# RMS-norm sums of squares taken into the last output unit, filler matmuls left out, and the last output unit of a joint MLP cut in two by tokens

## The diff under test

- The sums over features of the squares that are ready are issued inside the last output unit ahead of norms 2, 3 and 4; only the last square's sum is left behind it. Norm 4 adds four squares on VectorE and has TensorE sum the other four, in four buffers of squares.
- Norms 2 and 3 handle their last chunk in two token halves, latent first: gate, square, sum, root, reciprocal, broadcast. They issue no keep_clock matmuls; norm 4 issues one fewer pair ahead.
- Norm 2 makes all latent items first, then the context ones, and the first panel of the joint MLP is multiplied in that order, 256 columns at a time.
- The last output unit of the joint MLP is computed in two token halves (out_halves); norm 3's latent half is finished during the second half's matmuls. The second half of norm 3 is made inside the first products of the latent attention.
- The next panel's low halves are made among the items, behind the reciprocal.
- In the latent attention the copy of a constant table on ScalarE is issued earlier, V scaling moves from VectorE to ScalarE, one high half is issued at another place, the sums of the cq squares stand inside the kv product, and ScalarE's exponential table is loaded by hand behind two roots (one in each mixer).

```diff
...
-         dict(layer=0, which=1, name="norm_mlp", cols=slice(0, TJ), slot=2, adds=7, r_bank=6,
-              items=[(c, w) for c in range(DC) for w in range(2)], sq=[e_sq[:, n, :] for n in range(2)], acc=e_row),
-         dict(layer=1, which=0, name="norm_mix", cols=slice(0, TJ), slot=4, adds=7, r_bank=3,
+         dict(layer=0, which=1, name="norm_mlp", cols=slice(0, TJ), slot=2, adds=6, split=7, r_bank=(6, 7),
               items=[(c, w) for w in range(2) for c in range(DC)], sq=[e_sq[:, n, :] for n in range(2)], acc=e_row),
-         dict(layer=1, which=1, name="norm_mlp", cols=slice(0, T), slot=0, adds=6, r_bank=6,
-              items=[(c, 0) for c in range(DC)], sq=[e_sq[:, n, 0:T] for n in range(2)], acc=e_row[:, 0:T])]
+         dict(layer=1, which=0, name="norm_mix", cols=slice(0, TJ), slot=4, adds=6, split=7, r_bank=(3, 5),
+              items=[(c, w) for w in range(2) for c in range(DC)], sq=[e_sq[:, n, :] for n in range(2)], acc=e_row),
+         dict(layer=1, which=1, name="norm_mlp", cols=slice(0, T), slot=0, adds=4, r_bank=(6,),
+              items=[(c, 0) for c in range(DC)], sq=[e_sq[:, n, who] for who in (slice(0, T), slice(T, TJ))
+                                                     for n in range(2)], acc=e_row[:, 0:T])]
...
-    def b_root(n):
+    def b_root(n, p=0):
         job = NORMS[n]
-        act.wait_ge(b_summed, n + 1)
-        nc.scalar.activation(small[:, 16:16 + job["tiles"]].unsqueeze(2),
-                             psum[:, job["bank"]:job["bank"] + job["tiles"], 0:1], ACT.Sqrt,
+        ts = part_tiles(job, p)
+        act.wait_ge(b_summed, job["n_part"] + p + 1)
+        nc.scalar.activation(small[:, 16 + ts.start:16 + ts.stop].unsqueeze(2),
+                             psum[:, job["bank"] + ts.start:job["bank"] + ts.stop, 0:1], ACT.Sqrt,
...
+                nc.scalar.preload_act_table_set("exp_and_others")
...
                 pos.e += 1
+        act.wait_ge(lat_added, 1)
+        b_square(2, 7, 0)
         act.wait_ge(bank_free, pos.u + 2)
-        b_square(2, 7)
+        b_square(2, 7, 1)
+        for p in range(2):
+            b_root(2, p)
+        b_hi(2, range(DC))
     def high_half(what, k, u):
...
     def latent():
-        unit_of, in_steps, behind = {}, False, []
+        unit_of, in_steps, behind, later = {}, False, [], []
...
                 if (what, k) == ("cq", 0):
-                    hi_next(0, 0, 1, pos.e, SLOT, lambda: b_root(3))
-                    b_hi(3, range(2 * DC))
+                    b_root(3, 0)
+                    b_hi(3, range(0, 4))
+                    act.wait_ge(bank_free, pos.u + 2)
+                    b_square(3, 7, 1)
+                    b_hi(3, range(4, 6))
+                    b_root(3, 1)
+                    hi_next(0, 0, 1, pos.e, SLOT)
+                    b_hi(3, range(6, 2 * DC))
...
-                    act.wait_ge(phase_loaded[3], 16)
-                    tell(sel_made, creg_r[0:64, l_bsel_cols], creg[0:64, l_bsel_cols], ACT.Copy)
...
                                          bias=l_eps[0:64, 1:2]).then_inc(e_rooted, 1)
+                    nc.scalar.preload_act_table_set("exp_and_others")
+                    act.wait_ge(e_row_done, LAT_ROOT["v"])
+                    for t in V_SIDE:
+                        act.wait_ge(v_made, t + 1)
+                        nc.scalar.activation(l_v[:, t, 0:TJ], psum[:, V_SIDE[t], :], ACT.Copy,
+                                             scale=small[:, 24 + 2 * t:25 + 2 * t]).then_inc(v_scaled, 1)
...
-    stage(4, 2, 2, 4, peel=1, lead=lambda: b_root(2), then=lambda: b_hi(2, range(2 * DC)))
+    stage(4, 2, 2, 4, peel=1, lead=lambda: None, then=lambda: b_hi(2, range(DC, 2 * DC)))
...
     stage(4, 2, 1, 2, extra=final_square, peel=4)
-    act.wait_ge(bank_free, pos.u + 2)
-    b_square(3, 7)
+    act.wait_ge(half_added, 1)
+    b_square(3, 7, 0)
...
-    def b_inverse(n):
+    def b_inverse(n, p=0):
         job = NORMS[n]
-        r = small[:, 16:16 + job["tiles"]]
-        dve.wait_ge(b_rooted, n + 1)
+        ts = part_tiles(job, p)
+        r = small[:, 16 + ts.start:16 + ts.stop]
+        dve.wait_ge(b_rooted, job["n_part"] + p + 1)
         step(V.reciprocal(r, r))
-        for t in range(job["tiles"]):
-            V.tensor_scalar(b_diag[:, t, :], ident, r[:, t:t + 1], float(D), ALU.mult,
+        for t in ts:
+            V.tensor_scalar(b_diag[:, t, :], ident, r[:, t - ts.start:t - ts.start + 1], float(D), ALU.mult,
...
-    def b_apply(n):
+    def b_apply(n, among={}):
...
         for i in range(0, count + 2, 2):
+            for job in among.get(i, ()):
+                job()
...
                     b_add(2, k - 10)
-                gated_unit(k % 8, pos.u % 2, pos.e + 1, pos.u, 0, 2, True)
+                if k == 15:
+                    dve.wait_ge(gemm_done, pos.e + 1)
+                    for w, (s, n) in enumerate(((lat_added, 1), (bank_free, 1))):
+                        xs = x[:, 7, who_cols(w)]
+                        V.scalar_tensor_tensor(xs, psum[:, pos.u % 2, who_cols(w)], mod(0, 2, 7, w), xs, ALU.mult,
+                                               ALU.add).then_inc(s, n)
+                    freed(pos.u)
+                else:
+                    gated_unit(k % 8, pos.u % 2, pos.e + 1, pos.u, 0, 2, True)
...
                 pos.e += 1
-        b_add(2, 6)
     def relu2(bank, e, u, dst, fs, gn, two=False):
...
                 b_add(3, k - 2)
+            if final and k == 7:
+                dve.wait_ge(half_done, 1)
+                V.scalar_tensor_tensor(x[:, 7, 0:T], psum[:, 6, 0:T], mod(0, 5, 7, 0), x[:, 7, 0:T], ALU.mult,
+                                       ALU.add).then_inc(half_added, 1)
+                return
...
         stage(4, 2, 1, 2, evac_out, peel=4 if final else 0)
-        if final:
-            b_add(3, 6)
     def mlp_latent():
...
     def latent():
...
-        norm_begin(3)
+        def second_half():
+            dve.wait_ge(gemm_done, pos.e)
+            xs = x[:, 7, T:TJ]
+            V.scalar_tensor_tensor(xs, psum[:, (pos.u - 1) % 2, T:TJ], mod(0, 5, 7, 1), xs, ALU.mult,
+                                   ALU.add).then_inc(bank_free, 1)
+            freed(pos.u - 1)
+        b_inverse(3, 0)
+        b_apply(3, {4: (second_half,), 6: (lambda: b_inverse(3, 1), lambda: lo_half(0)),
+                    8: (lambda: lo_half(1),)})
...
-        b_add(4, 4)
-        b_add(4, 5)
...
     even()
-    norm_begin(2)
+    b_inverse(2, 0)
+    b_inverse(2, 1)
+    b_apply(2, {10: (lambda: lo_half(0),), 14: (lambda: lo_half(1),)})
...
+    def b_broadcast(n, p=0):
         job = NORMS[n]
-        c0 = job["cols"].start
-        if n > 1:
-            keep_clock(3, psum[:, 7, 0:T])
-        for t in range(job["tiles"]):
+        c0, alone = job["cols"].start, job["parts"] == 1
+        if n > 1 and alone:
+            keep_clock(1 if n == 4 else 3, psum[:, 7, 0:T])
+        for t in part_tiles(job, p):
             pe.wait_ge(b_diag_made, job["n_diag"] + t + 1)
-            ins = mm(psum[:, job["r_bank"], c0 + t * P:c0 + (t + 1) * P], mean_w, b_diag[:, t, :], start=True,
+            ins = mm(psum[:, job["r_bank"][p], c0 + t * P:c0 + (t + 1) * P], mean_w, b_diag[:, t, :], start=True,
...
         ins.then_inc(b_spread, 1)
-        if n > 0:
+        if n > 0 and alone:
...
     def three(out, s, k, m, cols):
...
                 bank(pos.u + m)
-            for k in range(DC):
-                pe.wait_ge(hl_ready, DC + k + 1)
-                pe.wait_ge(hc_ready, DC + k + 1)
-                for m in range(2):
-                    ins = three(psum[:, (pos.u + m) % 2, :], s, k, m, slice(0, TJ))
-                    if k == DC - 1:
-                        ins.then_inc(gemm_done, 1)
+            for w in range(2):
+                for k in range(DC):
+                    pe.wait_ge((hl_ready, hc_ready)[w], DC + k + 1)
+                    for m in range(2):
+                        ins = three(psum[:, (pos.u + m) % 2, who_cols(w)], s, k, m, who_cols(w))
+                        if w == 1 and k == DC - 1:
+                            ins.then_inc(gemm_done, 1)
...
                         pe.wait_ge(st_y, 8 + 2 * kk + 2)
+                    if k == 15 and kk == 3:
+                        for p in range(2):
+                            b_sums_ahead(2, p, 7)
...
+        def out_halves(s):
+            for w in range(2):
+                out = psum[:, 6 if w == 0 else (pos.u + 1) % 2, who_cols(w)]
+                for k in range(16):
+                    if w == 1 and k == 4:
+                        b_sums(3, 0)
+                    if w == 1 and k == 10:
+                        b_broadcast(3, 0)
+                    w_hi, w_lo = wh[s][:, k * P:(k + 1) * P], wl[s][:, k * P:(k + 1) * P]
+                    g_hi, g_lo = (g[:, k * TJ + w * T:k * TJ + (w + 1) * T] for g in (gh, gl))
+                    mm(out, w_hi, g_hi, start=k == 0, stop=False)
+                    mm(out, w_hi, g_lo, start=False, stop=False)
```

(93 more changed lines are left out.)

51 lines of the change are left out of this document (29 added, 22 removed).

## The program it belongs to

```python
def rms_norm(x, g):
    y = x * lax.rsqrt(jnp.mean(x * x, axis=-1, keepdims=True) + 1e-6)
    return y * g
def modulate(h, shift, scale):
    return h * (1 + scale) + shift
def squared_relu_mlp(h, w1, w2):
    return jnp.square(jax.nn.relu(h @ w1)) @ w2          # 1024 -> 4096 -> 1024
...
for i in range(2):                                        # second_block
    h_lat = modulate(rms_norm(x, norm_mix[i]), sh1, sc1)
    h_ctx = modulate(rms_norm(ctx, norm_mix[i]), csh1, csc1)
    y_lat, y_ctx = even_mixer(...) if i == 0 else odd_mixer(...)   # odd: latent attention, 16 heads
    x = x + g1 * y_lat
    x = x + g2 * squared_relu_mlp(modulate(rms_norm(x, norm_mlp[i]), sh2, sc2), w1, w2)
    if i == 0:
        ctx = ctx + cg1 * y_ctx
        ctx = ctx + cg2 * squared_relu_mlp(modulate(rms_norm(ctx, norm_mlp[i]), csh2, csc2), w1, w2)
```

## The kernel as it stood

| what | value |
|---|---|
| median of 3 runs | 2137.14 us |
| profiled execution | 2139.11 us, span 2137.3 us |
| mean granted TensorE clock | 0.987 of full |
| TensorE matmul (PE) busy | 2061.3 us, 96% of the span |
| VectorE (DVE) busy | 1547.8 us, 72% |
| ScalarE (ACT) busy | 930.8 us, 44% |
| chain that ended last | PE 81%, DVE 12%, ACT 3%, issue 3%, DMA 1% |

### Profiler output for the unedited kernel

The page is one execution under the profiler, slowest core; times in us unless marked ns, Lnnn a source line. Parts: engine busy times, 40 slices in busy tenths (PEclk is TensorE's granted clock), DMA queues, the critical chain, the costliest instruction groups (busy, mean ns, idle before and its releaser), DMA issues.

```text
span 2137.3 us, 37888 instructions
## 1 busy us (share of the span) xinstructions
PE 2061.3 (96%) x14296; PEld 1766.2 (83%) x14296; DVE 1547.8 (72%) x2708; ACT 930.8 (44%) x1553; POOL 30.0 (1%) x60
## 2 busy tenths in 40 slices
PE   7999999999999999899999999999999999899998
PEld 6889978889889998788986677788887875579987
DVE  7776768776787667888656676767787565778853
ACT  5554635554565444466533545321111234454332
POOL 0000000000000000000000000000000000000000
PEclk9999999999999999999999999999999999999999
DMA  7665525665555542354541011224545522013443
GB/s 279 257 218 189 196 80 183 249 241 182 189 194 173 206 162 100 122 193 169 188 164 59 24 57 66 101 96 157 196 158 200 211 82 79 21 41 138 177 177 137
DMA packets 50513, 326.48 MB, mean 153 GB/s; under 512 B 5360, under 2 KB 8688, under 8 KB 17264
## 3 DMA queue, kind: packets, MB, share of 16 engines
q1 hardware_dynamic: 42480, 266.62, 34.6%
q0 software_dynamic: 7936, 58.53, 7.4%
HBM read 324.07 MB, written 1.05 MB: 152 GB/s over the span
## 4 chain that ended last, share of the span: by engine, by line
PE 81%; DVE 12%; ACT 3%; issue 3%; DMA 1%; DVEq 0%; SPq 0%; ACTq 0%
PE psum L2228 14%; PE psum L2173 8%; PE psum L2174 8%; PE psum L2175 8%; PE psum L2229 7%; PE psum L2285 4%; PE psum L2286 3%; PE psum L2287 3%; PE psum L2783 3%; DVE w_lo L1222 3%; PE psum L2784 1%; PE psum L2642 1%; PE psum L2622 1%; ACT w_hi L714 1%; PE psum L2306 1%
## 5 line engine op out<-in xcount | busy, mean ns | idle before, releaser
L714 ACT ACTIVATE w_hi<-raw 128x1024 fp32r<-128x1024 f32 (+1 forms) x542 | 515.2, 991 | 604.8 <-PE psum L2175 364.2
L1222 DVE TENSOR_TENSOR w_lo<-raw,w_hi 128x1024 fp32r<-128x1024 f32 (+1 forms) x534 | 589.7, 1145 | 159.6 <-ACT w_hi L714 145.5
L2228 PE MATMUL psum<-h_both,w_hi 128*128 128x512 f32 x1344 | 476.8, 398 | 3.6 <-DVE rope_tmp L1272 2.6
L2229 PE MATMUL psum<-h_both,w_lo 128*128 128x256 f32 x1344 | 378.1, 281 | 0.0
L2228 PEld LDWEIGHTS psum<-h_both,w_hi 128*128 128x128 f32 x1344 | 253.3, 188 | 65.2 <-DVE rope_tmp L1272 2.6
L2173 PE MATMUL psum<-h_both,w_hi 128*128 128x256 f32 (+1 forms) x792 | 255.1, 322 | 7.5 <-DVE x_res L1436 2.0
L2229 PEld LDWEIGHTS psum<-h_both,w_lo 128*128 128x128 f32 x1344 | 255.3, 190 | 0.0
L2174 PE MATMUL psum<-h_both,w_hi 128*128 128x256 f32 (+1 forms) x792 | 251.4, 317 | 0.0
L2175 PE MATMUL psum<-h_both,w_lo 128*128 128x256 f32 (+1 forms) x792 | 251.3, 317 | 0.0
L2285 PE MATMUL psum<-g_both,w_hi 128*128 128x256 f32 x704 | 201.8, 287 | 1.2 <-DVE w_lo L1222 1.2
L2286 PE MATMUL psum<-g_both,w_hi 128*128 128x256 f32 x704 | 199.1, 283 | 0.0
(11 more groups left out here) (405 smaller groups left out, 3558.9 us busy)
## 6 DMA issues: line engine op xcount, KB each, us to landing
raw<-in_weights SPq DMA_DIRECT2D x207, 1024.0 KB, 4.8
raw_ada<-in_ada POOLq DMA_DIRECT2D x48, 1024.0 KB, 5.1
raw<-in_weights SPq DMA_DIRECT2D x64, 704.0 KB, 4.1
arena<-in_rpb POOLq DMA_DIRECT2D x1, 2048.0 KB, 12.6
arena<-in_fox_c POOLq DMA_DIRECT2D x1, 1696.0 KB, 8.7
const_region<-in_latent_c POOLq DMA_DIRECT2D x1, 1335.0 KB, 6.4
const_region<-in_even_c POOLq DMA_DIRECT2D x1, 1191.0 KB, 8.0
x_res<-in_x_lat SPq DMA_DIRECT2D x4, 256.0 KB, 7.1
```

What stands on the lines that cost most here:

```text
L714: nc.scalar.activation(wh[s][:, a], raw[s][:, a], ACT.Copy).then_inc(hi_ready, 1)
L1222: V.tensor_tensor(wl[s][:, a], raw[s][:, a], wh[s][:, a].bitcast(F32), ALU.subtract).then_inc(lo_ready, 1)
L2228: mm(psum[:, o, :], w_hi, h_both[:, :, k, 0:T], start=k == 0, stop=False)
L2229: ins = mm(psum[:, o, 0:T], w_lo, hh[:, k, 0:T], start=False, stop=k == DC - 1)
```

## A guess before measuring

TensorE was taken to bound the kernel nearly everywhere, but to wait at the norms for a serial chain. Gains of 3.3, 6, 1.6 and 3 us sum to 14, less 1.5 for the clock: 12.5 us, giving 2124.5 us, range 2118 to 2131.

## Timing with the edit

The kernel needs nearly the same time, 0.23% less.

The changed kernel took 2131.14 us (median of 20 runs, 2125.97 to 2134.28); the kernel before took 2135.76 us in the 20 runs beside them (2132.22 to 2138.34). The ratio is 0.9977, with a 95% interval of 0.9970 to 0.9984: faster by 0.23%, or 4.6 us, where 12.5 us had been forecast.

A forecast was written before the change was run, and what follows sets the result against it.

The forecast's parts named there:

- the first item starts 5.7 us earlier, two low halves take 2.4 us back, 3.3 us remain: Norm 2: wait from last output matmul to first item falls from 9.3 to about 3.6 us; net gain about 3.3 us.
- VectorE has 13 to 14 us left behind the unit, so 6.5 us less, and the two halves cost 0.6 us: Norm 3: VectorE's items, ending about 20.5 us after the last output unit, need 13 to 14 us; net gain 6 us.
- 1.6 us, since the sums are ahead and two additions fewer stand behind gates: Norm 4: sums ahead and fewer additions behind gates gain 1.6 us; its own waits for additions were 2.2 us.
- perhaps 2 us from the waits and 1 us from the tables: Latent attention: TensorE's 5.1 us wait for ScalarE's squares shrinks by perhaps 2 us; early exponential tables gain 1 us.
- 1.5 us lost at norm 2 without fillers: Norm 2: TensorE idles some 3 us without fillers, first products may run at the lower clock; 1.5 us taken off.

## Afterwards

### Why the prediction was wrong

The forecast was 2124.5 us (12.5 us less), and the time fell by 4.6 us. The direction was right. The sum had been made of 10.9 us from the three norms, 3 us from the latent attention and 1.5 us lost to the clock; as measured, all of the gain came from the latent attention and none from the norms.

**Main cause.** The gain comes from the latent attention, and the norms, 10.9 us of the forecast, give nothing or cost. With the edits in the latent attention (and a hand-made table load in each of the two mixers) alone, all three norms as before, the kernel took 2129.12 us, 0.9971 of the kernel before (0.9960 to 0.9982); the full change has 0.9977. With these edits put back and the new norms kept it took 2141.25 us, ratio 1.0022, slower than before by 4.7 us. Two costs that the forecast had at nothing or too small eat what the norms save. One is the place of the sums of squares: with nothing but these moved from inside the last output unit to behind it, at norms 2 and 4, the kernel took 2125.13 us, ratio 0.9949 (0.9934 to 0.9965), 6 us better than the full change. The other is the clock: the runs of the full change stand at half clock for 53 us on average, those of the kernel before for 41. The two overlap, since moving the sums behind the units also brought the half clock down to 43 us.

**Norm 2, step "the first item starts 5.7 us earlier, two low halves take 2.4 us back, 3.3 us remain".** The parts were sized well: the first item came 4.3 us behind the last matmul instead of 9.3, 5.0 us less, and the items took 15.0 us (1351.2 to 1366.1) instead of 12.7. The step that failed is that sums put ahead were taken as free. Sixteen small matmul records, two columns wide, stand in front of the output unit's last three matmuls and take 1.7 us (1344.37 to 1346.05) of TensorE's own path, where the unit ran without a wait. The stage (from a weight conversion ahead of the norm to the one behind the joint MLP's first gemm) shrank by 1.3 us, from 35.3 to 34.0. Of the missing 2 us, 0.9 belong to the clock: the same new code took 33.1 us in a profile with 6.8 us at half clock, as the kernel before had, instead of 10.2, and there its first item came 3.4 us behind the last matmul. With the sums behind the unit they run while VectorE gates and ScalarE squares the last chunk, and the stage took 31.7 us, also with 6.8 us at half clock: 3.6 us less than before, close to the 3.3 forecast. TensorE at norm 2 of the changed kernel, the sums inside the unit:

```profile
1344.21 0.50 PE L2401 MATMUL psum<-base_c,norm_blk 128*128 128x2 f32 x4
1344.57 0.59 PE L2392 MATMUL psum<-base_c,norm_blk 128*128 128x2 f32 x4
1345.01 0.59 PE L2401 MATMUL psum<-base_c,norm_blk 128*128 128x2 f32 x4
1345.46 0.59 PE L2392 MATMUL psum<-base_c,norm_blk 128*128 128x2 f32 x4
```

And with the sums behind the unit, whose last matmul is the first of these lines:

```profile
1345.54 0.39 PE L2835 MATMUL psum<-h_both,w_lo 128*128 128x512 f32 x1
1345.77 0.50 PE L2401 MATMUL psum<-base_c,norm_blk 128*128 128x2 f32 x4
...
1347.02 1.48 PE L2392 MATMUL psum<-base_c,norm_blk 128*128 128x2 f32 x12
```

These matmuls have only two columns, but each needs weights of its own: 1.7 us for 16 is 105 ns each. The Trainium skill, page "TensorE: Matmul & The Clock Gate", section "LDWEIGHTS (loading the stationary operand)", gives the load as its columns over 1.2, in ns, which for 128 columns is about 107 ns; the trace agrees.

**Norm 3, step "VectorE has 13 to 14 us left behind the unit, so 6.5 us less, and the two halves cost 0.6 us".** Both terms were mis-sized. The unit in halves, with sums and a broadcast between its matmuls, took 2.8 us more, not 0.6: in a kernel whose clock did not fall there, the stretch from the first output matmul to the last was 90.15 us instead of 87.33, where 96 matmuls of 256 columns instead of 48 of 512 explain the 0.6 and the other 2.2 us are the sums and the broadcast on TensorE. And VectorE's items ended 17.6 us behind the unit (1723.9 to 1741.5) instead of 20.5, 2.9 us less: the forecast had summed its work and left out that it must wait for the second half's root. That root needs a sum which TensorE issues only between the third and the fourth chunk of the cq product. VectorE stands idle for 2.50 us there and for 0.68 us at the broadcast, and TensorE waits 2.9 us for the item behind. The two terms cancel: with norm 3 alone put back the kernel took 2132.73 us, ratio 0.9981 against 0.9977. With the second sum and broadcast issued one or two chunks sooner the idle 3.2 us fell to 1.3, and the kv product ended 20.9 us behind the unit instead of 23.3 (with no half clock there instead of 3.4 us); the total (ratio 0.9968, 0.9957 to 0.9980) doesn't separate it from the full change.

**Norm 4, step "1.6 us, since the sums are ahead and two additions fewer stand behind gates".** Wrong. The last addition that the sums inside the unit need ends as late as the output matmuls reach them, so TensorE waits 1.14 us, then takes 1.5 us for the sums with its last six matmuls still to come. From the last attention step to the first product of the last MLP it took 25.4 us, against 25.5 for the old code in a profile with the same 6.8 us at half clock, and 23.5 for the old code in a profile with only 3.4 us. With the sums behind the unit it took 23.5 us with 6.8 us at half clock: the fewer additions and fillers are worth 2 us in these profiles, which the place of the sums had eaten.

**Latent attention, step "perhaps 2 us from the waits and 1 us from the tables".** Right on the waits for squares, too small as a sum: alone these edits brought 6.2 us (0.29%), and putting them back in the full change cost 9.6 us (2141.25 against 2131.14 us; 0.45% by the ratios). From the kv product to the output projection TensorE is idle for 14.3 us in the two kernels without the edits and for 8.7 and 8.9 us in the two with them, some 5.5 us less. The waits for squares fell by 2.9 us, from 5.1 to 2.2. What the sum had not priced are a wait of 1.3 us inside the kv product and two of 0.8 and 0.9 us at the first of the attention's steps, all three ended by VectorE; the last stood behind three blocks of V (2.06 us) that ScalarE scales now. The 1 us for the tables is not borne out: the exponential table's load (1.28 us) stood between the first scores and their exponential, but TensorE never waited for it. VectorE had the first weights (the scaled exponentials) ready at 1835.7 us, and TensorE turned them at 1838.8, when its own work ahead was done. TensorE at this step in the kernel before:

```profile
1830.43 0.76 PE L2901 MATMUL psum<-l_row_r,const_region_r 64*128 64x256 f32 x2 [0.88 <-DVE arena L2077]
1831.12 3.78 PE L2165 MATMUL psum<-base_c 128*128 128x256 f32 x8
...
1838.77 1.04 PE L2622 MATMUL psum<-base_c,scratch 128*128 128x128 f32 x8
```

And in the changed kernel:

```profile
1823.42 0.50 PE L3029 MATMUL psum<-l_row_r,const_region_r 64*128 64x256 f32 x2
1823.85 1.99 PE L2240 MATMUL psum<-base_c 128*128 128x256 f32 x8
...
1828.96 1.04 PE L2713 MATMUL psum<-base_c,scratch 128*128 128x128 f32 x8
```

The last of these lines came 11.1 us after the first scores (1827.7 to 1838.8) and now comes 7.4 us after them (1821.6 to 1829.0). Of the 3.7 us, 0.9 are the wait; 2.8 are TensorE's own matmuls, eight fillers among them, that ran at half clock. The same stretch before and in the changed kernel (window, length, busy and count per engine, granted clock, DMA):

```profile
1827.70:1840.00 12.30, 11.43 (x49) 7.54 (x49) 8.20 (x18) 5.11 (x11) 0.00 (x0) 0.72 0.00 0
```

```profile
1821.59:1834.00 12.41, 12.41 (x70) 8.25 (x71) 7.51 (x19) 5.28 (x12) 0.00 (x0) 1.00 0.01 1
```

In the same 12.3 us the changed kernel gets 70 matmuls done instead of 49, without an idle gap, and at 2.4 GHz throughout instead of a mean of 0.72. But that is one profile of each: over all runs the edits alone left the time at half clock as it was (40 us, 41 before), so by that measure their gain is the waits and not the clock. The Trainium skill, page "ScalarE: Activation LUTs", section "What ACT_TABLE_LOAD costs", gives 1283 ns for the load; the 1.28 us of the trace agree.

**The clock, step "1.5 us lost at norm 2 without fillers".** Too small, and not at norm 2 alone. Over all runs the full change stands at half clock for 53 us and the kernel before for 41. Between runs of one kernel 1 us more at half clock goes with 0.31 us more time, so the 12 us are worth an estimated 3.7 us. With the latent attention's edits put back it is 56 us against 41 on the same chip, an estimated 4.6 us, which is the whole 4.7 us that this kernel lost. With norm 2 alone put back it is 45 us, with norm 3 alone 49, and with the sums behind the units 43. So the norms' edits lengthen the half clock; the place of the sums is shown to be one part of that, and what the fillers left out and the halves do is not told apart. At norm 2 the clock stood at half for 10.2 us instead of 6.8, in three of the four profiles of the new norm 2 with its sums inside the unit. Against the fourth that cost 0.9 us: the fall came 0.2 us behind the last matmul instead of 3.5, and the last sums and the broadcast ran at 1.2 GHz ahead of the first item. The first panel itself did not lengthen: from the first item to the last it is 15.0 us in all four, since VectorE's items end last there, and TensorE had caught up and stood idle for 1.0 us between 1364 and 1366.

The clock moved single profiles by more than the norms did. Near 1630 us, in code that the change does not touch, it fell in the changed kernel (first window) and not in the one before (second window; the columns are those of the last two).

```profile
1628.00:1640.00 12.00, 9.20 (x28) 7.11 (x28) 7.92 (x13) 0.00 (x0) 0.53 (x1) 0.72 0.52 200
```

```profile
1628.00:1640.00 12.00, 9.20 (x42) 7.41 (x40) 9.58 (x15) 2.00 (x2) 0.53 (x1) 1.00 0.52 195
```

TensorE is busy for 9.2 us in both, and pauses for 2.8 us in both, as in all eight profiles. The clock fell behind this pause in the four kernels with norm 2's sums inside the output unit, and in none of the four others (the kernel before, the latent attention's edits alone, norm 2 put back, the sums behind the units). How the one leads to the other, nearly 300 us later, is open, and one profile of each kernel does not show it. Ahead of the next norm the output stretch took 92.9 us with that fall and 90.2 without.

The kernel with norm 2 put back has the ratio of the full change, 0.9977: it lacks the 1 to 2 us that the new norm 2 gains in its stage, and stands at half clock for 8 us less, an estimated 2.4 us. Open is how the norms' costs divide further: norm 2 and norm 3, put back one at a time in the full change, each cost and gave nothing that the intervals (about 0.1% to either side) would show. Of the 6 us that the place of the sums brought, the two stages show 4.2 (2.3 at norm 2, 1.9 at norm 4), 0.9 of them from the clock at norm 2.

### What to carry to other kernels

Work that is taken from behind a TensorE-bound unit and put inside it is not hidden but paid in full; here it was hidden behind the unit, in the time in which TensorE would wait for the gate and the square anyway. When a serial chain is cut in two, price the second half's chain too: who issues its link, and what stands in that engine's order before it. Where fillers go or waits move, compare the granted clock of all runs and not of one profile. Read the start of each phase for waits of all engines together; here some 5.5 us of TensorE's waits for ScalarE and VectorE around such a start were worth more than three reordered norms. And a long instruction in such a place, like the table load, costs nothing while TensorE has work of its own until its result is due.

### What the runs showed of the hardware

Small matmuls two columns wide, each with weights of its own, took 105 ns each, against 0.23 us of one of 512 columns. The granted clock fell to 1.2 GHz for 3.4, 6.8 or 10.2 us at a time, 40 to 56 us in all of a run, and within one kernel a run took 0.31 us longer for each us of it. The old code of norm 2 took 33.7 us with 3.4 us of it and 35.3 us with 6.8; the new code 33.1 us with 6.8 and 34.0 us with 10.2. The same pause of 2.8 us in the joint MLP lowered the clock in four profiles and not in four others.
